# Four PSUM pairs for the first gathers, a one-hot matrix in quarters, and last output columns stored by token tiles

**Trace summary.** How to read it: one execution, slowest core, us unless ns; L and a number is a source line. 1 busy time by engine, 2 the same in 40 slices (tenths; PEclk the granted TensorE clock), 3 DMA queues, 4 the chain that set the end, 5 groups by cost and what they waited for, 6 DMA issues and landing times.

```text
span 1794.1 us, 29712 instructions; the slowest of 8 cores (1776.1 to 1794.1 us)
## 1 busy us (share of the span) xinstructions
PE 1576.2 (88%) x11198; PEld 1030.3 (57%) x11198; DVE 773.7 (43%) x1211; ACT 678.4 (38%) x1148; POOL 143.3 (8%) x282
## 2 busy tenths in 40 slices
PE   2787888999999899899999999999579898998995
PEld 2453445656656665544444446888466666666762
DVE  4654444343433333221211222244417665765775
ACT  4665565655565465811111110133212332223221
POOL 0010202002002100011111100001010010010100
PEclk9897898999999999999999999999889999999998
DMA  9559996998998999647777735334489799697995
GB/s 247 207 81 114 118 118 97 115 113 114 114 116 107 116 114 123 165 112 127 129 137 129 118 71 167 121 118 120 82 179 243 182 214 251 158 226 195 224 253 215
DMA packets 56353, 266.96 MB, mean 149 GB/s; under 512 B 9360, under 2 KB 9616, under 8 KB 48080
## 3 DMA queue, kind: packets, MB, share of 16 engines
q0 software_dynamic: 27168, 152.06, 59.2%
q1 hardware_dynamic: 29040, 112.92, 18.8%
HBM read 408.61 MB, written 73.40 MB: 269 GB/s over the span
## 4 chain that ended last, share of the span: by engine, by line
PE 72%; DVE 10%; DMA 6%; issue 6%; ACT 4%; DVEq 0%; ACTq 0%; another core or an unknown queue 0%; SPq 0%
PE psum L983 13%; PE psum L1110 12%; PE psum L1214 7%; PE psum L1130 6%; PE psum L1116 6%; PE psum L995 6%; PE psum L1227 5%; DMA arena<-wbf 5%; DVE arena L1762 3%; PE psum L1090 3%; PE psum L1063 2%; PE psum L1179 2%; DVE arena L1722 2%; PE psum L1150 2%; ACT arena L1316 1%
## 5 line engine op out<-in xcount | busy, mean ns | idle before, releaser
L983 PE MATMUL psum<-arena 128*128 128x512 bf16 x1072 | 275.4, 396 | 4.3 <-DMA arena<-win 2.2
L1214 PE MATMUL psum<-arena 128*128 128x224 bf16 x2048 | 219.9, 261 | 14.7 <-DMA arena<-wbf 10.4
L1110 PE MATMUL psum<-arena 128*128 128x512 bf16 x1024 | 226.2, 379 | 0.0
L1214 PEld LDWEIGHTS psum<-arena 128*128 128x128 bf16 x2048 | 197.8, 99 | 46.9 <-issue 19.3
L1356 ACT ACTIVATE arena<-psum 128x512 bf16<-128x512 f32 x320 | 174.1, 572 | 77.4 <-PE psum L1063 63.6
L1110 PEld LDWEIGHTS psum<-arena 128*128 128x128 bf16 x1024 | 100.2, 98 | 120.6
L983 PEld LDWEIGHTS psum<-arena 128*128 128x128 bf16 x1072 | 104.4, 101 | 113.1 <-issue 29.1
L1516 DVE SCALAR_TENSOR_TENSOR arena<-psum,arena 64x512 bf16<-64x512 f32 (+1 forms) x121 | 90.6, 749 | 148.5 <-ACT arena L1325 147.6
L1762 DVE TENSOR_TENSOR arena<-psum,arena 128x1024 f32<-128x1024 f32 x128 | 149.8, 1220 | 6.4 <-PE psum L1239 5.0
L1227 PE MATMUL psum<-arena 128*128 128x512 bf16 x512 | 124.2, 394 | 18.7 <-DVE arena L1744 7.1
L1440 ACT ACTIVATE arena<-psum,arena 64x512 bf16<-64x512 f32 x128 | 87.3, 682 | 124.2 <-PE psum L1227 123.4
(11 more groups left out here) (166 smaller groups left out, 1807.5 us busy)
## 6 DMA issues: line engine op xcount, KB each, us to landing
wbf<-wexp POOLq DMA_DIRECT2D x108, 512.0 KB, 47.2
arena<-wbf SPq DMA_DIRECT2D x108, 512.0 KB, 12.6
arena<-wexp POOLq DMA_DIRECT2D x84, 512.0 KB, 10.5
arena<-win POOLq DMA_DIRECT2D x58, 512.0 KB, 10.8
arena<-xs SPq DMA_DIRECT2D x24, 1024.0 KB, 11.3
arena<-wobf SPq DMA_DIRECT2D x18, 1024.0 KB, 5.9
wobf<-wo POOLq DMA_DIRECT2D x8, 1024.0 KB, 64.3
arena<-wup POOLq DMA_DIRECT2D x16, 512.0 KB, 12.1
```

The costliest lines, as they stand in the source:

```text
L983: r = e.matmul(PS(s["bank"], 0, s["width"]), lhsT=wslot[slot][:, k, :], rhs=rhs, start=(k == 0), stop=(k == 15))
L1110: r = e.matmul(PS(bank), lhsT=wt[:, k, :], rhs=hTo[:, k, tl:tl + 512], start=(k == 0), stop=(k == 15))
L1214: r = e.matmul(PS(bank, f * 256, f * 256 + 4 * CAP), lhsT=Wv[:, k, :], rhs=X[:, k, e4 * 4 * CAP:(e4 + 1) * 4 * CAP], start=(k == 0), stop= ...
```

**Timings so far.**

| what | value |
|---|---|
| time, median of 3 runs | 1798.14 us (1795.36 to 1798.4) |
| the profiled execution's own time | 1795.76 us |
| its span, slowest core (core 1) | 1794.1 us |
| spans of the 8 cores | 1776.1 to 1794.1 us |
| TensorE busy, share of the span | 88% |
| VectorE (DVE) busy | 43% |
| ScalarE (ACT) busy | 38% |
| matmuls of the gathers (L1179), all four groups | 512 |

**Computes.**

```python
def hierarchical_moe(h, w_router_group, w_router_expert, w_gate_e, w_up_e, w_down_e):
    ...
    hid = jax.nn.silu(jnp.einsum('td,edf->tef', t, w_gate_e)) * jnp.einsum('td,edf->tef', t, w_up_e)
    out = jnp.einsum('tef,efd->td', hid * combine[:, :, None].astype(hid.dtype), w_down_e)
    return out.reshape(B, S, D)
...
        h = rms_norm(x, g_ffn)
        x = x + hierarchical_moe(h, w_router_group, w_router_expert, w_gate_e, w_up_e, w_down_e)
```

**Change tried.** The sixteen gathers of the first group take four PSUM pairs in turn (4, 6, 2, 0) instead of two. The one-hot matrix of each group is made by four VectorE operations, of two token tiles each, and a gather's matmuls wait for the quarter that they read. Column block 2 of the output is stored in two parts and block 3 in four, each after the additions of its own token tiles; blocks 0 and 1 are stored whole as before.

```diff
--- before.py
+++ after.py
@@ -640,7 +640,7 @@
 
     plan = []
     n = Counter()
-    bank_free = {4: [], 6: []}
+    bank_free = {0: [], 2: [], 4: [], 6: []}
     combq = []
     added = {}
     combined = {}
@@ -649,14 +649,14 @@
         f["kind"] = kind
         plan.append(f)
 
-    def pair():
-        b = 4 + 2 * (n["pair"] % 2)
+    def pair(first=False):
+        b = (4 + 2 * (n["pair"] % 2)) if not first else (4, 6, 2, 0)[n["pair"] % 4]
         n["pair"] += 1
         return b, bank_free[b]
 
     def gather(G):
         for k in range(16):
-            b, free = pair()
+            b, free = pair(G == 0)
             put("gather", G=G, k=k, bank=b, free=free)
             bank_free[b] = [("X_act" if k % 2 == 0 else "X_dve", 8 * G + k // 2 + 1)]
         b, free = pair()
@@ -1167,12 +1167,12 @@
             kind = s["kind"]
             if kind == "gather":
                 G, k, b = s["G"], s["k"], s["bank"]
-                w.wait_ge(sem["onehot"], G + 1)
                 for name, count in s["free"]:
                     w.wait_ge(sem[name], count)
                 if G == 0:
                     w.wait_ge(sem["h2_bf"], 8)
                 for tg in range(4):
+                    w.wait_ge(sem["onehot"], 4 * G + tg + 1)
                     bank, c0 = b + tg // 2, (tg % 2) * 256
                     for th in range(2):
                         t = tg * 2 + th
@@ -1708,9 +1708,10 @@
             if kind == "onehot":
                 G = s["G"]
                 w.wait_ge(sem["onehot_turn"], 2 * G)
-                e.tensor_tensor(out=P.rearrange("p t (e s) -> p t e s", s=SLOTS),
-                                in0=pos[:, :, G * 4:G * 4 + 4].unsqueeze(3).to_broadcast([128, 8, 4, SLOTS]),
-                                in1=iota.unsqueeze(1).unsqueeze(1).to_broadcast([128, 8, 4, SLOTS]), op=ALU.is_equal).then_inc(sem["onehot"], 1)
+                for tg in range(4):
+                    e.tensor_tensor(out=P[:, tg * 2:tg * 2 + 2, :].rearrange("p t (e s) -> p t e s", s=SLOTS),
+                                    in0=pos[:, tg * 2:tg * 2 + 2, G * 4:G * 4 + 4].unsqueeze(3).to_broadcast([128, 2, 4, SLOTS]),
+                                    in1=iota.unsqueeze(1).unsqueeze(1).to_broadcast([128, 2, 4, SLOTS]), op=ALU.is_equal).then_inc(sem["onehot"], 1)
                 if G == 0:
                     vector_route_tail(e, w, done)
                     w.wait_ge(sem["route"], ROUTE_ALL)
@@ -1948,10 +1949,13 @@
                 if i in CONV_AT:
                     wr.wait_ge(sem["slice_used"], i - NR + 1)
                     plain_slice(e, wr, i)
+            last = {(s["n"], s["tg"]): s["no"] for s in routed if s["kind"] == "combine"}
             for n in range(4):
-                wr.wait_ge(sem["y_add"], max(s["no"] for s in routed if s["kind"] == "combine" and s["n"] == n) + 1)
-                e.dma_start(out=y_v[:, :, n * 512:(n + 1) * 512], in_=x1[:, :, n * 512:(n + 1) * 512]).then_inc(sem["y_stored"], 16)
-            wr.wait_ge(sem["y_stored"], 16 * 4)
+                for tg in ((0, 8),) if n < 2 else ((0, 4), (4, 8)) if n == 2 else ((0, 2), (2, 4), (4, 6), (6, 8)):
+                    wr.wait_ge(sem["y_add"], last[n, tg[1] // 2 - 1] + 1)
+                    e.dma_start(out=y_v[:, tg[0]:tg[1], n * 512:(n + 1) * 512],
+                                in_=x1[:, tg[0]:tg[1], n * 512:(n + 1) * 512]).then_inc(sem["y_stored"], 16)
+            wr.wait_ge(sem["y_stored"], 16 * 8)
 
     block = es.enter_context(nc.Block())
     block.tensor(tensor)
```

**Forecast.** PSUM was taken to pace the first group's gathers and bandwidth to bound the last stores. Gains of 5.0 us (gathers) and 2.2 us (end) sum to 7.2 us from 1798.1, so 1791 us, range 1787.5 to 1795.

**Outcome.** New time over old: 0.9944, so faster.

The kernel after took 1786.9 us by the median of its runs, against 1798.14 us before. The ratio is 0.9944, with a 95% interval of 0.9924 to 0.9964, which is 10.1 us (6.5 to 13.7) of 1798.14. Measured a second time, beside the kernel before (1792.7 us there), it took 1780.1 us, ratio 0.9938 (0.9917 to 0.9958). Medians are of all runs, while ratios leave out those runs in which the cores of a die ran at a lower clock, so a gain is read from its ratio.

A forecast was written before the change was run, and what follows sets the result against it.

The forecast's parts named there:

- The first term: First group's gathers: the transposes behind them start near 1292.9 instead of 1297.83, 5.0 us gained.
- the second: End of the kernel: the flow of the last stores starts 2.2 us earlier, 2.2 us gained.
- The forecast of the gathers: First group's gathers: 11 left after the wait instead of 13, at 0.85 us each instead of about 1.14; 5.0 us gained.
- Its picture of the start: First group: first gather about 1.6 us earlier, five gathers before the sixth needs VectorE's first drain, wait until near 1281.3.
- the clock would fall to half behind the wait as before: Gathers behind the 2 us wait: half clock made four take 4.89 us instead of 3.4; that 1.5 us was kept.
- 0.85 us for a gather: The 11 gathers behind the wait: 0.85 us each, no longer limited by one pair of drains a period.
- The gap before the experts: TensorE's gap behind the transposes, before the expert stage: moves along with the earlier transposes.
- The three later one-hot matrices: Later groups' one-hot matrices in four pieces each: cost VectorE 0.3 us a time and have slack.
- The forecast of the end: Last stores: the last two, 4.19 MB, need 10.9 us at 385 GB/s and start 2.2 us earlier; 2.2 us gained.
- stays bound by bandwidth: Last stores: the flow that starts 2.2 us earlier remains limited by bandwidth, so the whole 2.2 us is gained.
- The strongest way to slower: Expert stage: loads meet other cores' in another pattern, waits grow by over 9 us, 1800 us; slower had chance 0.03.

The follow-up runs named there:

- six stores: Against the kernel after, the last column block stored in two parts instead of four; 1784.1 us against 1792.7 us for the kernel before, ratio 0.9949.

**Why the prediction was nearly right, and where its terms were off.**

The forecast was 1791 us with a range from 1787.5 to 1795, and faster. The kernel took 1786.9 us by the median of its runs, 0.6 us under the range; by the ratio it is 1788.0 us, inside it. The direction and the order of the causes held. The first term was too small and the second too large, and that the two misses partly cancel is luck; a third difference was in no term.

**The main cause** is that the first group's gathers no longer depend on the drains of two PSUM pairs. A drain is the copy of a pair's result out of PSUM by ScalarE or VectorE, and with two pairs TensorE had to wait for it again and again. With four pairs alone, and nothing else of the change, the kernel took 1784.6 us against 1793.1 us, a ratio of 0.9962 (0.9948 to 0.9976) or 6.8 us, and the transposes behind the gathers came 17.33 us after the one-hot operation instead of 25.31. The one-hot matrix in quarters alone changed nothing (ratio 1.0001, transposes at 25.51 us).

**The forecast of the gathers: 5.0 us. Measured: 7.8 us** (25.31 to 17.53). Its picture of the start was right: TensorE starts 1.7 us earlier (0.84 us after the one-hot operation, not 2.54), five gathers run before the routing tail makes it wait, the wait ends 8.69 us after the start (forecast 8.8), and eleven gathers are left. Two terms failed.

- The prediction said that the clock would fall to half behind the wait as before, and kept 1.5 us for it. It also left that wait at its old 2 us. The wait was 1.04 us, because five gathers with a slow start fill 6.81 us; three had filled 3.92 us before, so the prediction's own rows gave 6.5 us for five. The granted clock stayed 1.00 in the 8.7 us behind the wait, and none of the 1.5 us came. The size was wrong for the kernel before too: there the four slow gathers and their wait took 4.89 + 0.58 = 5.47 us, and at full clock four gathers still took 2 x 2.27 = 4.54 us by the drains, so half clock had cost 0.9 us. One core of the kernel before kept full clock behind a wait of 1.88 us, and its transposes came 0.93 us earlier than in the other seven.
- The prediction took 0.85 us for a gather, half of the 1.69 us that two took. Such a row holds, once, the time in which the last matmul runs out; in a row of eleven it counts once in all. Eleven gathers took 8.43 us up to the next matmul, 0.77 each: 0.9 us less than forecast.

The slot matmuls before the transposes took 0.2 us less than the forecast had for them and the wait ended 0.1 us earlier. 1.5 + 0.9 + 0.2 + 0.1 is 2.7 us, and the miss is 2.8; the rest is rounding in the prediction's own sum, whose terms end the last gather at 1292.15 us where it says 1292.3.

**The gap before the experts: forecast to move along unchanged. Measured: 0.7 us longer.** From the first transpose matmul to the first expert matmul the kernel before took 4.4 us and the kernel after 5.2 us by the median of the cores (4.9 in the second execution), so 7.0 of the 7.8 us reach the experts. In each of 64 profiled cores the first expert matmul followed 1.4 to 1.9 us behind the end of a 16 KB instruction fetch that began behind the transposes, and that fetch took 1.15 us before and 1.8 after. This goes together in every core, but no run moved the fetch alone.

**How the gain of the pairs divides.** With four pairs for the first four gathers only, the transposes came at 22.32 us: 3.0 us are the run-ahead during the routing tail, the clock included, and the other 4.8 us are the later gathers, which run at 0.77 us each instead of 1.14, and the wait of 0.96 us before the transposes, which is gone. With two pairs a pair's next gather waits until its last one has been written, handed over and drained, 2.27 us in all; with four pairs in turn that round is shorter than four gathers (3.1 us), and TensorE sets the pace.

**The three later one-hot matrices** in four pieces were said to have slack. With the quarters alone the ratio was 1.0001, which shows no cost, but its interval is 3 us either way. What they cost is small where it can be seen: the first four pieces took 2.50 us instead of 2.29.

**The forecast of the end: 2.2 us. Measured: 1.1 us** (17.7 to 16.65 us by the median of the cores; 1.0 us with the stores alone). The earlier start came as forecast: the last 4.19 MB begin to flow 3.3 us behind the first of the last eight additions instead of 5.6. The failed step is "stays bound by bandwidth", which took all 16 DMA engines to end together. In core 1 the flow took 12.4 us instead of 11.1, and its last microsecond ran at 23 GB/s, one engine. With whole stores, a 16 KB instruction fetch in the flow goes with a longer flow in every core (11.0 to 11.5 us in twelve cores without it, 11.7 to 13.1 in twelve with it), and the earlier flow of the eight smaller stores meets it more often (27 of 32 cores). But with eight stores the flow took 12.0 us or more in the five cores without the fetch too, so whether the fetch, the number of stores or both lengthen it stays open.

**The rest is open.** The touched stages give 7.0 + 1.1 = 8.1 us (29.74 to 22.69 and 17.7 to 16.65, by the medians of the cores). The timed runs say 10.1 us (6.5 to 13.7) in the first measurement and 11.1 (7.5 to 14.9) in the second, so 2 to 3 us would have come from the expert stage, though both intervals hold 8.1. That stage was 475.8 us in the profile before and 470.7 and 470.1 in two profiles of after, but also 473.5 with the quarters alone and 471.1 with the stores alone, which have no new pairs. The other three with new pairs had 472.5 (the pairs alone), 470.6 (for four gathers only) and 471.2 us (six stores). What makes it long or short is TensorE's wait for the weights. Waits of the kernel after in that stage, core 4 (463.7 us long), us in total, times, longest:

```profile
PE psum L1214 <- DMA arena<-wbf: 5.7, 6, 1.8
...
PE psum L1227 <- DMA arena<-wbf: 1.5, 1, 1.5
```

and core 1 (479.3 us long):

```profile
PE psum L1214 <- DMA arena<-wbf: 12.7, 8, 2.9
...
PE psum L1227 <- DMA arena<-wbf: 5.2, 3, 3.3
```

10.7 us of the 15.6 between the two cores are these waits. A line through the 64 cores of eight profiled executions has 1.06 us of stage for 1 us of wait. The waits were 18.2 us by the median of the cores before, 13.5 after, 15.5 and 14.2 with quarters or stores alone, and 12.7 to 14.2 in the four other executions with new pairs. That leans to the pairs, by little: one profiled execution of each kernel does not tell a cause in the change from the spread between executions. The strongest way to slower that the prediction named, longer waits for weights, is the same quantity; it did not happen.

**What to carry to other kernels.**

When TensorE and two draining engines take turns on PSUM, compare one buffer's full round (write, hand over, drain, hand over) with the number of buffers times the write alone; here 2.27 us against 2 x 0.77 said that two pairs cost 0.37 us a gather and that four (3.1 us) were more than enough; by the same sum, an estimate, three (3 x 0.77 = 2.3 us) would just do, which was not run. Making a consumer's input ready earlier brings nothing while the consumer's next wait is for the same engine, which is busy with something else: 1.7 us earlier at the start were 0 at the end. Take the pace of a burst from its long rows, not from half of a short one, and look at the granted clock behind a wait separately from the wait.

**What the runs showed that was not expected.**

- The granted clock held at 1.00 behind idle times of 1.0 and 1.2 us and, up to the transposes, through idle times of 0.58 us in every 2.27; behind 2.0 and 2.6 us it was 0.65 over the next 4.9 us. It is not the length of one wait alone: behind 1.88, 1.91 and 1.93 us it stayed full in three cores and behind 1.94 us it fell in two, and with four pairs for four gathers only it fell in six of eight cores behind 0.96 us.
- The wait before the first expert matmul, which the profile puts down to nothing, ended 1.4 to 1.9 us behind a 16 KB instruction fetch in all 64 profiled cores.
- A single DMA engine can set the end of a kernel: tails of about 1 us at 22 to 27 GB/s behind 4.19 MB at 385, in cores in which a 16 KB instruction fetch fell among the stores. The profile shows that fetch only as one packet of a queue with 0.4 to 0.6% share.
- In one execution of the kernel after, the cores differ in the expert stage by up to 16 us (463.7 to 479.3 us), two thirds of it waits for weights, while the time to the transposes repeats to 0.02 us.
